# First mixer of an encoder: fp32 blocks from raw weights, small transfers on another queue, conv taps by pairs

## What was changed

- The gate's block and the query and key blocks (units 0 and 1) are multiplied in fp32: raw weights from the ring by the unrounded features `hn32`, one product per chunk. Units 0 and 1 get neither a high nor a low part; `hn32` moves to another place in the scratch area.
- The gate's parameters, `gla_gain` and the conv weights are issued by SyncE, the former behind units 0 and 1, the latter with the later parameters.
- VectorE makes all scaled chunks first and their low parts behind them.
- The conv taps are made for blocks 0 and 1 ahead of the third `head_norm`, and for 2 and 3 before the gated outputs.
- The low parts of units 12 and 14 and of `yb` go from GpSimd to VectorE; the rounding of unit 14 stands ahead of that of the conv half.
- At the routing GpSimd clears most of `hn`'s tile 0 early, the copies of tokens and of normed tokens are interleaved, and the first gather waits for the fourth of the six pairs of copies.

```diff
-        w_g_lo = sb("w_g_lo", [P, KC, 2 * RANK], f32r)
-        w_g_hi = sb("w_g_hi", [P, KC, 2 * RANK], f32r)
+        w_g = sb("w_g", [P, 2, KC, 2 * RANK])[:, 0, :, :]
...
-        MIX_POOL = [mix_unit(0, 0, 0) + u for u in range(0, 2 * NSPLIT[0], 2)]
+        RAW = 2
+        MIX_POOL = range(RAW, 2 * NSPLIT[0] - 4, 2)
...
+            def gate_params():
+
+                sp.wait_ge(sem("pool_step"), 1)
+                sp.dma_start(wgate[0:RANK, 0:256], A["gla_w_gate_fwd"][0]).then_inc(sem("gla_params_in"), 16)
...
             def later_params():
 
+                with nc.allow_non_contiguous_dma("1664 single elements, once"):
+                    sp.dma_start(gla_gain[:, :], A["gla_norm_w"].rearrange("a d -> d a")).then_inc(sem("route_in"), 16)
+                    for t in range(3):
+                        sp.dma_start(conv_w[:, t, :], A["sc_conv_w"][0, t, :].rearrange("(c p) -> p c", p=P)).then_inc(sem("route_in"), 16)
...
             pool.wait_ge(sem("pool_step"), 2)
-            pool.wait_ge(sem("w_g_in"), 16)
-            nc.gpsimd.tensor_copy(w_g_hi[:, :, :], w_g_in).then_inc(sem("pool_step"), 1)
-            pool.wait_ge(sem("pool_step"), 3)
-            nc.gpsimd.tensor_tensor(w_g_lo[:, :, :], w_g_in, w_g_hi[:, :, :].bitcast(f32), ALU.subtract).then_inc(sem("pool_step"), 1)
-            for u in range(0, 14, 2):
+            pool.memset(hn[:, 0, 0:6 * P + P], 0.0).then_inc(sem("pool_step"), 1)
+            for u in MIX_POOL:
                 low_mix(pool, nc.gpsimd, 0, u)
-            for t in (1, 2, 0):
-                cols = slice(TILE_AT[t], TILE_AT[t] + TILE_N[t])
-                pool.wait_ge(sem("y_hi"), t if t else 3)
-                nc.gpsimd.tensor_tensor(yb_lo[:, :, cols], rsT[:, :, cols], yb_hi[:, :, cols].bitcast(f32), ALU.subtract).then_inc(sem("yb_lo"), 1)
-            low_mix(pool, nc.gpsimd, 0, 14)
...
-            pool.memset(hn[:, 0, :], 0.0).then_inc(sem("pool_step"), 1)
+            pool.memset(hn[:, 0, 7 * P:D], 0.0).then_inc(sem("pool_step"), 1)
...
-                act.wait_ge(sem("pool_step"), 1)
-                act.dma_start(wgate[0:RANK, 0:256], A["gla_w_gate_fwd"][0]).then_inc(sem("gla_params_in"), 16)
...
-                    for t in range(3):
-                        act.dma_start(conv_w[:, t, :], A["sc_conv_w"][0, t, :].rearrange("(c p) -> p c", p=P)).then_inc(sem("gla_params_in"), 16)
...
             norm(0)
-            round_mix(0, 0, 0)
-            first_high(range(0, 4))
-            round_mix(0, 0, 1, (0,))
-            first_high(range(4, 8))
-            round_mix(0, 0, 1, (1,))
-            round_mix(0, 1, 0)
+            first_high(range(0, KC))
             act.wait_ge(sem("pool_step"), 2)
             act.wait_ge(sem("proj_ps"), PROJ["g"] + 1)
             nc.scalar.activation(gT[0:2 * RANK, :], B[2][0:2 * RANK, 0:T], ACT.Copy).then_inc(sem("q_ev"), 1)
+            round_mix(0, 1, 0)
+            round_mix(0, 1, 1)
...
             round_mix(0, 6, 1)
+            round_mix(0, 7, 0)
             act.wait_ge(sem("y_raw"), 3 + 4)
             act.wait_ge(sem("proj_ps"), PROJ["ab"] + 4)
             nc.scalar.activation(hnT_hi[:, 0:4, :], conv[:, :, :], ACT.Copy).then_inc(sem("y_hi"), 1)
-            round_mix(0, 7, 0)
             round_mix(0, 7, 1)
...
-                    act.wait_ge(sem("hnT_ps"), KC + 1 + 3)
-                    for t in tiles:
+                    def normed_out(i):
+                        t = tiles[i]
                         m = TILE_N[t]
+                        act.wait_ge(sem("hnT_ps"), KC + 1 + 3)
...
-                    for t in tiles:
-                        tokens_out(t)
+                    tokens_out(1)
+                    normed_out(1)
+                    normed_out(2)
+                    normed_out(0)
+                    tokens_out(0)
+                    tokens_out(2)
...
-                scaled(0)
-                for c in range(1, KC):
+                for c in range(KC):
                     scaled(c)
-                    low(c - 1)
-                low(KC - 1)
+                for c in range(KC):
+                    low(c)
...
+            def taps(blocks):
+                dve.wait_ge(sem("route_in"), 240)
+                dve.wait_ge(sem("z_ready"), blocks[-1] + 1)
+                for tap in range(3):
+                    for m in blocks:
...
             head_norm(1, 2)
+            taps((0, 1))
             head_norm(2, 0)
             low_mix(dve, nc.vector, 0, 11)
             conv_input(2)
             conv_input(3)
...
+            taps((2, 3))
+            gated_out(0, 1)
+            gated_out(1, 2)
+            gated_out(2, 0)
+            low_mix(dve, nc.vector, 0, 12)
+            for i, t in enumerate((1, 2, 0)):
+                cols = slice(TILE_AT[t], TILE_AT[t] + TILE_N[t])
+                dve.wait_ge(sem("y_hi"), i + 1)
+                nc.vector.tensor_tensor(yb_lo[:, :, cols], rsT[:, :, cols], yb_hi[:, :, cols].bitcast(f32), ALU.subtract).then_inc(sem("yb_lo"), 1)
...
-            low_mix(dve, nc.vector, 0, 15)
+            low_mix(dve, nc.vector, 0, 14)
...
-            for m in range(4):
-                mixed(m)
+            mixed(0)
+            mixed(1)
+            low_mix(dve, nc.vector, 0, 15)
+            mixed(2)
+            mixed(3)
...
             first_transposes()
-            pe.wait_ge(sem("pool_step"), 4)
+            pe.wait_ge(sem("w_g_in"), 16)
             for c in range(KC):
-                pe.wait_ge(sem("hnT_dve"), c + 1)
-                last = split_product(B[2][0:2 * RANK, 0:T], (w_g_hi[:, c, :], w_g_lo[:, c, :]), features(c, 0, T), c == 0, c == KC - 1)
+                pe.wait_ge(sem("hn_ready"), c + 1)
+                last = mm(B[2][0:2 * RANK, 0:T], w_g[:, c, :], hn32[:, c, :], start=(c == 0), stop=(c == KC - 1))
             last.then_inc(sem("proj_ps"), 1)
+
+            def raw_chunks(m, bank, chunks):
+
+                for c in chunks:
+                    pe.wait_ge(sem(f"mix_w{c // 4}"), 16)
+                    last = mm(bank[:, 0:T], slots[c // 4][:, c % 4 * W + m * P:c % 4 * W + m * P + P], hn32[:, c, :], start=(c == 0), stop=(c == KC - 1))
+                if chunks[-1] == KC - 1:
+                    last.then_inc(sem("proj_ps"), 1)
...
-            w = mix_weights(0, 0)
-            feature_major(w, 0, B[3])
+            raw_chunks(0, B[3], range(0, KC))
...
             for t in (1, 2):
-                for c in range(4 * t - 4, 4 * t):
-                    last = split_product(B[4][:, 0:T], w(c, P, 2 * P), features(c, 0, T), c == 0, c == KC - 1)
+                raw_chunks(1, B[4], range(4 * t - 4, 4 * t))
                 gate_tile(t)
-            last.then_inc(sem("proj_ps"), 1)
-            feature_pair(w, (2, 3), (B[5], B[6]))
+            raw_chunks(2, B[5], range(0, KC))
+            raw_chunks(3, B[6], range(0, KC))
             w = mix_weights(0, 1)
+            pe.wait_ge(sem("hnT_dve"), KC)
             feature_major(w, 0, B[7])
...
+                    if l == 0:
+                        pe.wait_ge(sem("hn_ready"), HN_BEFORE[2])
...
-                    pe.wait_ge(sem("hn_ready"), HN_BEFORE[2 + 2 * l])
+                    pe.wait_ge(sem("hn_ready"), HN_BEFORE[1] + 4 if l == 0 else HN_BEFORE[4])
```

More of the change, by code:

```diff
@@ L121, in build_program @@
         ROW = [2, 1, 0]
-        hT = rows[:, 3 * D:3 * D + KC * T].rearrange("p (c n) -> p c n", c=KC)
+        hT = rows[:, 6 * D - KC * T:6 * D].rearrange("p (c n) -> p c n", c=KC)
         with ExitStack() as plain:
@@ L129, in build_program @@
         scratch = sb("scratch", [P, SCRATCH])
-        w_g_lo = sb("w_g_lo", [P, KC, 2 * RANK], f32r)
-        w_g_hi = sb("w_g_hi", [P, KC, 2 * RANK], f32r)
+        w_g = sb("w_g", [P, 2, KC, 2 * RANK])[:, 0, :, :]
         assert SCRATCH + 4 * KC * RANK == (HOME - MIX_RING) * UNIT
-        w_g_in = ring[:, MIX_RING * UNIT + SCRATCH:MIX_RING * UNIT + SCRATCH + 2 * KC * RANK].rearrange("p (c r) -> p c r", c=KC)
         hnT_hi = sb("hnT_hi", [P, KC, T], f32r)
@@ L226, in build_program @@
         v = h[:, 0:3, 0:W]
-        hn32 = scratch[:, spent[0] - 48 - 2048 - 2048 - 3 * W - 8 * T:][:, 0:KC * T].rearrange("p (c n) -> p c n", c=KC)
+        hn32 = scratch[:, spent[0] - 48 - 2048 - 2048:][:, 0:KC * T].rearrange("p (c n) -> p c n", c=KC)
         squared = [la[:, :, :].rearrange("p a b -> p (a b)")[:, 0:D]] + [state[:, 4 * i:4 * i + 4, :, :].rearrange("p a b c -> p (a b c)") for i in range(2)]
@@ L327, in mix_low_done @@
             mine = n in MIX_POOL
-            return ("mix_lo_pool" if mine else "mix_lo_dve"), sum((i in MIX_POOL) == mine for i in range(n + 1))
+            return ("mix_lo_pool" if mine else "mix_lo_dve"), sum((i in MIX_POOL) == mine for i in range(RAW, n + 1))
         def low_mix(eng, ops, l, u):
@@ L333, in low_mix @@
             slot = u % MIX_RING
-            eng.wait_ge(sem("mix_hi"), n + 1)
+            eng.wait_ge(sem("mix_hi"), n + 1 - RAW)
```

(75 more changed lines are left out.)

## What the kernel has to compute

```python
def conv_gla_mixer(h, w_in, conv_w, wg_f, bg_f, wg_b, bg_b, gla_norm_w, w_out):
    u = h @ w_in                                   # 272 x 1024 times 1024 x 3104
    a_b, a_c, a_x, q, k, v, r, g_f, g_b = jnp.split(u, splits, axis=-1)
    y_a = a_b * centred_depthwise_conv3(a_c * a_x, conv_w)
    log_a_f = jax.nn.log_sigmoid((g_f @ wg_f + bg_f)) / GLA_GATE_TAU
    log_a_b = jax.nn.log_sigmoid((g_b @ wg_b + bg_b)) / GLA_GATE_TAU
    ...
    o = gla_chunked(forward) + gla_chunked(backward)
    o = o * lax.rsqrt(jnp.mean(o * o, axis=-1, keepdims=True) + NORM_EPS) * gla_norm_w
    y_b = o * jax.nn.silu(r)
    return jnp.concatenate([y_a, y_b], axis=-1) @ w_out

def reference(...):
    h = jnp.concatenate([meta, x], axis=1)
    for i in range(DEPTH):                         # 2
        hn = rms_norm(h, norm_mix[i])
        h = h + (conv_gla_mixer if i % 2 == 0 else gqa_axial_mixer)(hn, ...)
        h = h + hierarchical_moe(rms_norm(h, norm_ffn[i]), ...)
    return rms_norm(h, norm_final)
```

## Baseline

| | us |
|---|---|
| median of 3 runs | 727.29 (726.95 to 729.27) |
| profiled execution | 727.5 |
| its span | 725.4 |
| TensorE busy in the span | 629.6 |
| DMA, 200 to 400 us | 414 GB/s |
| TensorE's wait for `hnT_lo` of the conv half (L1225) | 1.3 |

### Profiler output for the unedited kernel

How to read it: one execution, slowest core, us unless ns; L and a number is a source line. 1 busy time by engine, 2 the same in 40 slices (tenths; PEclk the granted TensorE clock), 3 DMA queues, 4 the chain that set the end, 5 groups by cost and what they waited for, 6 DMA issues and landing times.

```text
span 725.4 us, 11354 instructions
## 1 busy us (share of the span) xinstructions
PE 629.6 (87%) x4820; PEld 407.6 (56%) x4820; DVE 273.4 (38%) x606; ACT 186.6 (26%) x374; POOL 65.0 (9%) x38
## 2 busy tenths in 40 slices
PE   3799999996899999789799999999789996777764
PEld 2488999986567457247234345668547473234331
DVE  2544536853113322321324498932323221211214
ACT  3466153414101010001003356832311110001003
POOL 1512133400000000000000550000000000000000
PEclk9999999997999999989999999999899998899889
DMA  9973333599599999999999534049999999999994
GB/s 301 283 240 117 117 117 105 194 422 376 195 424 422 400 421 419 421 421 422 418 397 386 218 148 152 23 153 417 400 396 421 421 419 421 421 422 420 421 403 172
DMA packets 58814, 233.33 MB, mean 322 GB/s; under 512 B 14402, under 2 KB 14708, under 8 KB 37252
## 3 DMA queue, kind: packets, MB, share of 16 engines
q1 hardware_dynamic: 54736, 232.28, 80.8%
q10 hardware_dynamic: 4020, 0.24, 0.4%
HBM read 231.44 MB, written 1.05 MB: 320 GB/s over the span
## 4 chain that ended last, share of the span: by engine, by line
PE 60%; DMA 13%; SPq 10%; DVE 9%; ACT 4%; issue 2%; ACTq 1%; POOL 0%; DVEq 0%
PE bank L1959 11%; DMA ring<-in_moe_w_up 7%; PE bank L2024 6%; PE bank L2048 6%; PE bank L1997 5%; SPq L414 5%; PE bank L1634 5%; PE bank L1636 4%; PE bank L1635 4%; PE bank L2011 4%; DMA ring<-in_moe_w_gate 4%; SPq L411 3%; PE bank L2121 2%; DMA tail<-in_moe_w_down 2%; SPq L417 1%
## 5 line engine op out<-in xcount | busy, mean ns | idle before, releaser
L1959 PE MATMUL bank<-ring,hnT 128*32 128x256 f32 (+1 forms) x1480 | 128.4, 429 | 31.3 <-DMA ring<-in_moe_w_up 13.4
L1959 PEld LDWEIGHTS bank<-ring,hnT 128*32 128x32 f32 x1480 | 64.8, 119 | 75.2 <-issue 34.2
L2048 PE MATMUL bank<-moe_scratch 128*128 128x512 f32 (+1 forms) x160 | 79.0, 617 | 3.7 <-DVE moe_scratch L1402 2.0
L1370 DVE TENSOR_TENSOR h<-bank,h 128x512 f32<-128x512 f32 (+1 forms) x80 | 55.1, 689 | 49.7 <-PE bank L2048 49.5
L1634 PE MATMUL bank<-hnT_hi,mix_hi 128*128 128x272 f32 x224 | 66.8, 298 | 2.4 <-DVE hnT_lo L1225 1.3
L1636 PE MATMUL bank<-hnT_lo,mix_hi 128*128 128x272 f32 x224 | 64.8, 289 | 0.0
L1635 PE MATMUL bank<-hnT_hi,mix_lo 128*128 128x272 f32 x224 | 64.4, 288 | 0.0
L1997 PE MATMUL bank<-ring,moe_scratch 128*32 128x512 f32 x404 | 58.6, 596 | 1.6 <-DMA spare<-in_moe_w_down 0.6
L2024 PE MATMUL bank<-sel,hn 128*128 128x256 f32 x240 | 59.0, 405 | 0.0
L2024 PEld LDWEIGHTS bank<-sel,hn 128*128 128x128 f32 x240 | 57.9, 336 | 0.0
L1387 DVE TENSOR_TENSOR moe_scratch<-moe_scratch,bank 128x256 f32<-128x256 f32 x16 | 6.7, 422 | 134.2 <-ACT moe_scratch L859 134.2
(11 more groups left out here) (330 smaller groups left out, 916.6 us busy)
## 6 DMA issues: line engine op xcount, KB each, us to landing
ring<-in_moe_w_gate SPq DMA_DIRECT2D x45, 1024.0 KB, 26.1
ring<-in_moe_w_down SPq DMA_DIRECT2D x44, 1024.0 KB, 19.1
ring<-in_moe_w_up SPq DMA_DIRECT2D x41, 1024.0 KB, 23.9
ring<-in_sc_w_in SPq DMA_DIRECT2D x12, 1024.0 KB, 11.8
tail<-in_moe_w_up SPq DMA_DIRECT2D x7, 1024.0 KB, 24.4
ring<-in_moe_w_gate SPq DMA_DIRECT2D x13, 512.0 KB, 6.4
ring<-in_moe_w_up SPq DMA_DIRECT2D x13, 512.0 KB, 7.2
ring<-in_moe_w_down SPq DMA_DIRECT2D x13, 512.0 KB, 18.4
```

Source lines behind the costliest of these rows:

```text
L1370: nc.vector.tensor_tensor(hh, B[[7, 4][k % 2]][0:n, :], hh, ALU.add).then_inc(sem(f"h_added{l}"), 1)
L1959: return mm(bank[at, :], xT[:, c, mine], right, start=(c == 0), stop=(c == KC - 1))
L2048: mm(B[[7, 4][k % 2]][0:m, :], selgT[:, TILE_AT[t]:TILE_AT[t] + m], y[:, half, :], start=True, stop=True).then_inc(sem(f"sc_ps{l}"), 1)
```

## Timing with the edit

Run time went down by 1.3%.

| | before | with the change |
|---|---|---|
| median, us | 728.28 (726.95 to 729.64, 4 runs) | 719.50 (717.92 to 719.52, 4 runs) |
| profiled execution / its span, us | 727.5 / 725.4 | 717.92 / 716.1 |

The ratio is 0.9874 with a 95% interval of 0.9848 to 0.9900: the kernel is faster by some 9 us, where 13 had been forecast.

What follows compares the result with a forecast made beforehand. TensorE was taken to bound the first layer's mixer, with expert weights streaming at DMA's rate behind it. Terms of 8.5, 1.3 and 4 us summed to 14, of which 13 were kept: 714 us, range 708 to 721.

Steps and rivals of the forecast that it cites:

- ScalarE's transfers hold up the norm, about 6 us: Front: without ScalarE's small transfers the squares can follow x's landing, and the norm is ready about 6 us earlier.
- Four fp32 blocks cost 3.1 us more, rounding and low parts leave the path, net 8.5 us: First layer's front: despite 3.1 us for fp32 blocks, the values block starts some 8.5 us earlier, the norm's gain included.
- 1.9 for the low part: Front: the low-part subtraction at 21.33 us, about 1.9 us longer than its later fellows beside GpSimd's, leaves the path.
- 3 for the first block's waits: Front: the first block no longer waits for rounding and low parts, about 3 us.
- The wait for the conv half goes: First layer's mixer: a 1.3 us wait goes, as VectorE finishes the taps in gaps without GpSimd beside it.
- The first gather starts about 4 us earlier: Routing: the gather needs four of six pairs of copies, less GpSimd's long clear, which gains about 4 us.
- Time taken off the mixer or the routing should move everything after it forward: From the first layer on: expert weights stream at DMA's rate behind the mixer, so time saved carries forward; no separate size.
- The way to a slower kernel that had been named: Late weights or gate parameters, or low TensorE clock; fp32 costs 3 us, low parts stall out blocks: about 732 us; slower 0.03.

## Review

### Why the prediction was right, and where its size was off

The kernel went from 728.28 to 719.50 us, where a gain of 13 us had been forecast. The main cause of the gain is an earlier start of the first layer's experts: 13.4 us, by four things, all of which were forecast. The main cause of what is missing is a hole of 3.1 us in TensorE's work at 350 us, which no term of the sum had. ("Lead" is how much earlier the changed kernel passes a point than the kernel before.)

- "ScalarE's transfers hold up the norm, about 6 us": right. The norm came 5.4 us earlier; with the transfers alone moved it came as early, but the kernel, at 723.54 us beside 727.37, kept 3.9 us of it at the conv blocks. The loss comes ahead of the query block, which began 3.5 us earlier: VectorE's first low part stood behind GpSimd's for longer and took 3.74 us in place of 2.30.
- "Four fp32 blocks cost 3.1 us more, rounding and low parts leave the path, net 8.5 us": right in kind, too large by 1 us. The values block, for which the 8.5 stood, began at 38.85 us in place of 46.30, 7.45 us earlier. Some of the error is in the sum: its own terms, 6 for the norm, 1.9 for the low part, 3 for the first block's waits, less 3.1, make 7.8. A block in fp32 took 3.93 us (3.8 forecast). The lead at the conv blocks was 7.8 us, 3.9 us more than the moved transfers gave; it comes with the raw blocks, the order of scaled chunks and the changed low parts together, which were not tried one by one.
- "The wait for the conv half goes": right. The lead grew from 7.8 to 9.4 us between the end of the second conv projection and that of the output blocks, where 1.3 us had been forecast, and VectorE's five extra steps (two low parts of 2.3 us, three of `yb`) held up nothing: TensorE waited for none of them. Which of the moved steps made it was not tried.
- "The first gather starts about 4 us earlier": right. The lead grew from 9.4 to 13.4 us, and with the old routing put back the changed kernel took 723.55 us in place of 719.50 (the two times are of different series; the gather itself started 4.1 us later).
- "Time taken off the mixer or the routing should move everything after it forward": this step failed. The transfers did move, by 13.6 us at the issue of layer 1's weights, but TensorE began layer 1 only 9.3 us earlier. In the gate stage of the last four experts TensorE ran 4 records, stood 3.09 us while a part of its own program was fetched, and ran on at the lower clock, so that the stage took 9.1 us in place of 5.2. Code that is never executed, put ahead of that stage, took the hole out of the changed kernel (716.43 us) and put one of 3.10 us into the kernel before (732.19 us beside 727.37). So it is the place of the code: the change had made TensorE's program some 80 instructions shorter ahead of it (40 weight loads and 40 matmul records fewer in the trace). That the wait is for the fetch is read from the traces: in all three kernels with the hole (the changed one, the changed one with the old routing, the one before with the added code) TensorE ran on 1.3 to 1.4 us behind the end of one packet of the instruction queue. An earlier arrival of TensorE and its low clock are not the cause: with the added code it waited as long (5.86 us beside 6.06), the clock was as low, and the hole was gone. The Trainium skill says, in "Runtime: NRT & Kernel Launch", section "Instruction fetch mechanics", that an engine's program is fetched in blocks of 16 KiB (256 instructions), ahead of its use, and that a taken branch breaks this. The trace agrees, as the stage stands behind a branch over the unused loop and one packet of the instruction queue is 16 KB (0.67 MB in 41 packets); the hole, 3.1 us, is longer than that packet's 1.1 us, as the packet only starts 0.8 us after TensorE has stopped.
- With the hole gone the kernel is still about 11 us faster in place of 13: the lead at layer 1's first transposes is 12.5 us (389.71 against 377.21), and in that trace 1.8 us more are lost in layer 1's experts, where TensorE's clock was low in other places (1.2 GHz for all of 500 to 510 us). That the clock took them was not tried.

The way to a slower kernel that had been named, with weights late and VectorE's low parts in the way of the output blocks, did not come: no wait of TensorE for weights or low parts is left between 21 and 150 us.

### What to carry to other kernels

Follow a lead from point to point through both traces, on the transfers as well as on the engines: where it shrinks by microseconds with no wait shown, look for "issue" in the chain of waits and for packets of the instruction queue beside it. Code behind a branch that is taken cost some 3 us here by its place alone, with the DMA engines busy throughout (whether it costs less beside idle ones was not tried), and a change that only shortens the program can move it there; code that is never executed tests this in both directions. When transfers are moved off an engine, look at what the earlier result then meets: moved alone, they brought the norm 5.4 us forward and the query block 3.5, as VectorE's low part then stood behind GpSimd's.

### What the hardware showed that was not expected

A fetch of TensorE's program that takes about 1.1 us by its packet stopped it for 2.84 to 3.10 us in three kernels, and for nothing in two others with the fetch at the same time, 1.8 to 1.9 us, after the stage's start: the changed kernel with added code and the kernel before with the transfers alone moved. That these two still had code to run is inferred from where it stands; no trace shows it. The fetch did not wait for TensorE: its packet came 5.7 to 6.1 us behind the one before it in all six kernels, and TensorE ran on 1.3 to 1.4 us after the packet's end.

VectorE's subtraction of two tensors in SBUF took 0.42 us alone, 2.30 us beside a GpSimd subtraction that ended at 23.34 us (VectorE's at 23.63), and 3.74 us where GpSimd's ended at 19.43 us (VectorE's at 19.72): it did not slow down but waited for the other's end. A larger one, 2.29 us alone, took 5.00 us (before) and 4.92 us (changed kernel) and ended 2.15 and 2.16 us behind GpSimd's, so nearly its whole own time came after. The Trainium skill states this in "SBUF — State Buffer", section "SBUF: two separate sides": the two engines share a pair of ports, and whichever starts first holds it for its whole instruction. The trace agrees, with 0.3 us between the two ends for the small subtraction.
